# A 31-tap convolution split into even and odd tokens, three half-length products in place of one, in a kernel of two transformer blocks

**Profiler page.** One profiled execution on the slowest core, in us unless ns is written; L12 is line 12 of the kernel. 1 busy time (PEld: TensorE's weight loads), 2 busy tenths in 40 slices (PEclk: granted clock), 3 DMA queues, 4 the chain that ended last, 5 costly groups with the idle time before them and its releaser, 6 DMA issues.

```text
span 1634.2 us, 19145 instructions
## 1 busy us (share of the span) xinstructions
PE 1597.6 (98%) x7642; PEld 1272.4 (78%) x7642; DVE 978.5 (60%) x1421; ACT 752.7 (46%) x1050; POOL 23.7 (1%) x44
## 2 busy tenths in 40 slices
PE   5999999999999999999999989999999999999998
PEld 2888767677788888888878866787888888888886
DVE  5877778787886566645755544465456544444223
ACT  4788665755554333333355654345334333333212
POOL 0000000000000000000000000000000000000000
PEclk9999999999999999999999999999999999999999
DMA  9344456563233322333212211222223323223321
GB/s 390 128 144 170 154 194 190 192 193 128 92 102 103 103 92 90 103 104 96 94 54 91 68 62 52 90 78 77 91 90 103 103 91 103 91 94 99 103 90 52
DMA packets 54104, 185.75 MB, mean 114 GB/s; under 512 B 7392, under 2 KB 7392, under 8 KB 53120
## 3 DMA queue, kind: packets, MB, share of 16 engines
q1 hardware_dynamic: 47472, 152.70, 29.1%
q0 software_dynamic: 5104, 18.72, 3.6%
q10 hardware_dynamic: 1440, 13.11, 1.9%
HBM read 173.91 MB, written 2.10 MB: 108 GB/s over the span
## 4 chain that ended last, share of the span: by engine, by line
PE 89%; DVE 5%; ACT 2%; DMA 2%; issue 1%; ACTq 0%; DVEq 0%
PE banks L1784 24%; PE banks L1785 24%; PE banks L1786 24%; PE banks L1919 3%; PE banks L2288 2%; PE banks L2290 2%; PE banks L2289 2%; DMA mod<-modr 2%; DVE w_lo L1015 1%; PE banks L2129 1%; ACT w_hi L473 1%; PE banks L2143 1%; PE banks L2177 0%; PE banks L1803 0%; PE banks L2083 0%
## 5 line engine op out<-in xcount | busy, mean ns | idle before, releaser
L1784 PE MATMUL banks<-h_hi,w_hi 128*128 128x512 f32 x1344 | 530.4, 395 | 4.8 <-DVE M L1553 2.7
L1785 PE MATMUL banks<-h_lo,w_hi 128*128 128x512 f32 x1344 | 525.1, 391 | 0.0
L1786 PE MATMUL banks<-h_hi,w_lo 128*128 128x512 f32 x1344 | 524.9, 391 | 0.0
L1015 DVE TENSOR_TENSOR w_lo<-raw,w_hi 128x1024 fp32r<-128x1024 f32 (+1 forms) x274 | 324.7, 1192 | 265.7 <-ACT w_hi L473 265.2
L473 ACT ACTIVATE w_hi<-raw 128x1024 fp32r<-128x1024 f32 (+1 forms) x274 | 280.2, 1026 | 159.6 <-PE banks L2290 76.9
L1784 PEld LDWEIGHTS banks<-h_hi,w_hi 128*128 128x128 f32 x1344 | 253.5, 189 | 67.2 <-issue 9.1
L1786 PEld LDWEIGHTS banks<-h_hi,w_lo 128*128 128x128 f32 x1344 | 253.4, 189 | 54.0
L1785 PEld LDWEIGHTS banks<-h_lo,w_hi 128*128 128x128 f32 x1344 | 253.5, 189 | 51.1 <-issue 0.2
L1784 PE MATMUL banks<-y_hi,w_hi 128*128 128x512 f32 x192 | 75.4, 393 | 0.0
L1786 PE MATMUL banks<-y_hi,w_lo 128*128 128x512 f32 x192 | 74.7, 389 | 0.0
L1785 PE MATMUL banks<-y_lo,w_hi 128*128 128x512 f32 x192 | 74.7, 389 | 0.0
(11 more groups left out here) (411 smaller groups left out, 2237.3 us busy)
## 6 DMA issues: line engine op xcount, KB each, us to landing
raw<-weights SPq DMA_DIRECT2D x263, 512.0 KB, 3.5
mraw<-modt POOLq DMA_DIRECT2D x32, 512.0 KB, 4.1
mod<-modr ACTq DMA_DIRECT2D x4, 2048.0 KB, 22.4
rep<-U SPq DMA_DIRECT2D x96, 64.9 KB, 2.4
raw<-weights SPq DMA_DIRECT2D x16, 256.0 KB, 3.2
rep<-U SPq DMA_DIRECT2D x32, 64.8 KB, 2.1
X<-x_in ACTq DMA_DIRECT2D x2, 1024.0 KB, 6.6
out<-Xt SPq DMA_DIRECT2D x8, 256.0 KB, 2.0
```

The lines of the kernel that those rows point to most:

```text
L1015: tt(slot(w_lo, c, 0, w), slot(raw, c, 0, w), slot(w_hi, c, 0, w).bitcast(F32), ALU.subtract).then_inc(S["lo"], 1)
L1784: mm(o, wh, r_hi, start=start, stop=False)
L1785: mm(o, wh, r_lo, start=False, stop=False)
L1786: return mm(o, wl, r_hi, start=False, stop=stop)
```

**Starting point.**

| | before |
|---|---|
| time, median of 3 runs | 1636.33 us (1633.75 to 1636.61) |
| the profiled execution | 1635.51 us |
| its span | 1634.2 us |
| TensorE (PE) busy | 1597.6 us, 98% |
| VectorE (DVE) busy | 978.5 us, 60% |
| ScalarE (ACT) busy | 752.7 us, 46% |
| mean granted TensorE clock | 0.993 of full speed |

**Computes.**

```python
def depthwise_conv(u, w, b, pad):
    y = lax.conv_general_dilated(
        u, w[:, None, :].astype(u.dtype), window_strides=(1,), padding=(pad,),
        dimension_numbers=("NWC", "WIO", "NWC"), feature_group_count=u.shape[-1])
    return y + b.astype(u.dtype)

def conformer_conv(va, vg, p):
    u = va * jax.nn.sigmoid(vg)
    u = depthwise_conv(u, p["conv_w"], p["conv_b"], CONV_PAD)
    return jax.nn.silu(layernorm(u, p["ln_g"], p["ln_b"]))

def even_mixer(h, h0, p):
    z = h @ p["w_in"]
    va, vg, ga, xb, gb = jnp.split(
        z, [W_CONV, 2 * W_CONV, 3 * W_CONV, 3 * W_CONV + W_LRU], axis=-1)
    y_a = conformer_conv(va, vg, p) * jax.nn.silu(ga)
    y_b, hT = rglru_branch(xb, p, h0, True)
    y_b = y_b * jax.nn.silu(gb)
    return jnp.concatenate([y_a, y_b], axis=-1) @ p["w_out"], hT
```

**Patch.** The 31 taps are taken apart by parity. With E and O the even and odd tokens, and A and B the even and odd taps, an output of either parity is one common product, (A + B) on E, and one product of a difference of tokens: A on the odd tokens less the even ones, B on odd tokens shifted by one less the even ones. Each of the three has 256 columns and four steps instead of eight. `U` is written with its tokens apart by parity; VectorE makes the two differences in the context heads, the GpSimd queue stores the three halves in the scratch tensor `halves`, and SyncE loads them from there into one `rep`. The common product goes to bank 2, the others to the halves of bank 3; ScalarE evicts the common product, VectorE adds it to both, and VectorE sums the taps.

```diff
@@ program
-    U = p("U", (NT + 1) * UW)
+    U = p("U", (NT + 1) * UW + 16)
-    rep = [p(f"rep{k}", 4 * RW) for k in range(2)]
+    rep = p("rep", 4 * 3 * RW)
+    halves = nc.dram_tensor("halves", (NT, 32, 4, 3, HW), F32, kind="Internal").ap()
+    odd_d, tap_sum, both = p("odd_d", HW), p("tap_sum", T), p("both", TH)
+    def by_parity(t):
+        return t.rearrange("p (t two) -> p two t", two=2)
+    def split_tokens(t):
+        return t.rearrange("p (two w) -> p two w", two=2)[:, :, 0:TH]
@@ sp
         def replicas(i):
-            e.wait_ge(S["uu"], i + 1)
-            if i > 1:
-                e.wait_ge(S["mm"], C["cw", i - 2] + 1)
-            for j in range(4):
-                for s in range(4):
-                    n = T + 7 if s < 3 else T + 6
-                    e.dma_start(rep[i % 2][32 * s:32 * s + 32, j * RW:j * RW + n],
-                                U[32 * j:32 * j + 32, (i + 1) * UW + 8 * s:(i + 1) * UW + 8 * s + n]).then_inc(s_rep[i % 2], 16)
+            e.wait_ge(S["halves"], 128 * (i + 1))
+            if i:
+                e.wait_ge(S["mm"], C["cw", i - 1] + 1)
+            n = TH + 3
+            for s in range(4):
+                e.dma_start(rep[32 * s:32 * s + 32, :].rearrange("p (q w) -> p q w", w=RW)[:, :, 0:n],
+                            halves[i].rearrange("p j q w -> p (j q) w")[:, :, 4 * s:4 * s + n]).then_inc(s_rep, 16)
-            if WHOLE[c]:
-                replicas(NAMES[c][1])
+            if c >= 2 and WHOLE[c - 2]:
+                replicas(NAMES[c - 2][1])
@@ pool
             e.dma_start(mod_slot(n), modt[n, :, :]).then_inc(s_mraw[n % MOD_RING], 16)
+            if 0 < n <= NT:
+                e.wait_ge(S["uu"], n)
+                for j in range(4):
+                    lanes = slice(32 * j, 32 * j + 32)
+                    e.dma_start(halves[n - 1][:, j, 0:2, :], U[lanes, n * UW:(n + 1) * UW].rearrange("p (q w) -> p q w", w=HW)).then_inc(S["halves"], 16)
+                    e.dma_start(halves[n - 1][:, j, 2, :], odd_d[lanes, :]).then_inc(S["halves"], 16)
@@ act
         def convolved(i):
             product("cw", i)
-            fn(tile(U, i, T, UW), bank(3), ACT.Identity, bias=cb2[:, i:i + 1]).then_inc(S["cpe"], 1)
+            if i:
+                e.wait_ge(S["csum"], i)
+            fn(both[:, :], bank(2, TH), ACT.Identity, bias=cb2[:, i:i + 1]).then_inc(S["cpe"], 1)
@@ dve
+        def differences(i):
+            even, odd = U[:, (i + 1) * UW:(i + 1) * UW + HW], U[:, (i + 1) * UW + HW:(i + 2) * UW]
+            if i:
+                e.wait_ge(S["halves"], 128 * i)
+            own.wait()
+            own.did(tt(odd_d[:, :], U[:, (i + 1) * UW + HW + 1:(i + 2) * UW + 1], even, ALU.subtract))
+            own.wait()
+            tt(odd, odd, even, ALU.subtract).then_inc(S["uu"], 1)
@@ dve, context heads
             product("va", i)
-            stt(tile(U, i, T, UW, UW + HALO), tg[:, :], 1.0, bank(0), ALU.add, ALU.mult).then_inc(S["uu"], 1)
+            own.did(stt(split_tokens(U[:, (i + 1) * UW + HALO // 2:(i + 1) * UW + HALO // 2 + 2 * HW + 2]), by_parity(tg[:, :]), 1.0,
+                        by_parity(bank(0)), ALU.add, ALU.mult))
+            differences(i)
@@ dve, token heads
+        def tap_sums(i):
+            c = C["cw", i]
+            e.wait_ge(s_raw[c % RING], 16 * (c // RING + 1))
+            if i:
+                e.wait_ge(S["mm"], C["cw", i - 1] + 1)
+            tt(tap_sum[:, :], slot(raw, c, 0, T), slot(raw, c, T, T), ALU.add).then_inc(S["sga"], 1)
         def convolved(i):
             e.wait_ge(S["cpe"], i + 1)
-            if i:
-                e.wait_ge(S["csum"], i)
+            own.did(tt(by_parity(tile(U, i, T, UW)), bank(3).rearrange("p (two t) -> p two t", two=2),
+                       both[:, :].rearrange("p (a t) -> p a t", a=1).to_broadcast([P, 2, TH]), ALU.add))
+            own.wait()
             tt(csum[:, :], csum[:, :], tile(U, i, T, UW), ALU.add).then_inc(S["csum"], 1)
             e.wait_ge(S["sgat"], i + 1)
-            stt(tile(sga, i), tile(sga, i), 1.0, bank(2), ALU.add, ALU.mult).then_inc(S["sga"], 1)
+            stt(tile(sga, i), tile(sga, i), 1.0, bank(2), ALU.add, ALU.mult)
+            tap_sums(i)
@@ pe, token heads
             c = ready("ga", i)
             if i:
                 e.wait_ge(S["sga"], i)
+                e.wait_ge(S["cpe"], i)
             blocks(bank(2), c, h_hi, h_lo).then_inc(S["mm"], 1)
...
-            e.wait_ge(s_rep[i % 2], 256 * (i // 2 + 1))
+            e.wait_ge(s_rep, 64 * (i + 1))
             if i:
-                e.wait_ge(S["cpe"], i)
-            for step in range(8):
-                for j in range(4):
-                    a = j * RW + step
-                    last = mm(banks[32 * j:32 * j + 32, 3 * 512:4 * 512], slot(raw, c, (8 * j + step) * 32, 32), rep[i % 2][:, a:a + T],
-                              start=step == 0, stop=step == 7)
+                e.wait_ge(S["csum"], i)
+            for q, o in ((1, 3 * 512), (2, 3 * 512 + TH), (0, 2 * 512)):
+                if q == 0:
+                    e.wait_ge(S["sga"], i + 1)
+                for step in range(4):
+                    for j in range(4):
+                        a, w = (3 * j + q) * RW + step, (4 * j + step) * 32
+                        taps = tap_sum[:, w:w + 32] if q == 0 else slot(raw, c, (q - 1) * T + w, 32)
+                        last = mm(banks[32 * j:32 * j + 32, o:o + TH], taps, rep[:, a:a + TH], start=step == 0, stop=step == 3)
             last.then_inc(S["mm"], 1)
```

More of the change, by code:

```diff
@@ L22 @@
 EPS = 1e-6
-RW = T + 8
+TH = T // 2
+HW = UW // 2
+RW = TH + 4
 FFN_TILES = 22
@@ L132 @@
     "norm_t norm_hi norm_lo xp conv uhi ulo gread e2 mv sq thr scan sig uu "
-    "tgt sgb sgat sga cpe csum yact ybhi yblo ymu usum usq yln ysil yga yhi yalo res xsq xsum "
+    "tgt sgb sgat sga halves cpe csum yact ybhi yblo ymu usum usq yln ysil yga yhi yalo res xsq xsum "
     "lpad lcp dhi dsub dlo gsil gy gyhi gylo osq osum rbs "
@@ L228, in program @@
     s_mod0 = [ctx.enter_context(nc.semaphore(f"s_mod0_{j}")) for j in range(4)]
-    s_rep = [ctx.enter_context(nc.semaphore(f"s_rep{s}")) for s in range(2)]
+    s_rep = ctx.enter_context(nc.semaphore("s_rep"))
     s_mraw = [ctx.enter_context(nc.semaphore(f"s_mraw{s}")) for s in range(MOD_RING)]
@@ L294, in program @@
     place = {qk: n for n, qk in enumerate(first)}
-    u3 = U[:, :].rearrange("p (f w) -> p f w", w=UW)
+    u3 = U[:, 0:(NT + 1) * UW].rearrange("p (f w) -> p f w", w=UW)
     s1, s2, sqa, sqb = (at(f"s_{n}", T, limit // 32 * 32 - 2 * K * (n + 1)) for n in range(4))
@@ L1214, in dve @@
         e.wait_ge(S["norm_lo"], 2 * NT)
-        own.did(e.memset(u3[:, :, 0:HALO], 0.0))
-        own.did(e.memset(u3[:, :, HALO + T:UW], 0.0))
+        own.did(e.memset(u3[:, :, 0:HALO // 2], 0.0))
+        own.did(e.memset(u3[:, :, HALO // 2 + TH:HW + HALO // 2 + 1], 0.0))
+        own.did(e.memset(u3[:, :, HW + HALO // 2 + 1 + TH:UW], 0.0))
+        own.did(e.memset(U[:, (NT + 1) * UW:], 0.0))
         own.did(e.memset(ctx_state, 0.0))
         own.did(e.memset(csum[:, :], 0.0))
-        for k in range(2):
-            own.did(e.memset(rep[k][96:128, :].rearrange("p (j w) -> p j w", w=RW)[:, :, T + 6:T + 7], 0.0))
         own.wait()
@@ L2361, in lay_out @@
     cw = a["ev_conv_w"][0]
-    taps = np.zeros((NT, 4, 32, 4, 8, 32), np.float32)
+    taps = np.zeros((NT, 4, 32, 2, 4, 4, 32), np.float32)
     for n in range(CONV_K):
         for q in range(32):
-            taps[:, n // 8, q, :, n % 8, q] = cw[n].reshape(NT, 4, 32)[:, :, q]
+            taps[:, n // 8, q, n % 2, :, n // 2 % 4, q] = cw[n].reshape(NT, 4, 32)[:, :, q]
     taps = taps.reshape(NT, P, CW)
```

**Effect.** The edit cost 2.8% of the run time.

| | before | after |
|---|---|---|
| time, median | 1635.99 us (4 runs, 1633.75 to 1636.61) | 1680.96 us (4 runs, 1679.78 to 1681.32) |
| ratio to before, 95% interval | | 1.0276 (1.0261 to 1.0291) |
| span of the profiled execution | 1634.2 us | 1678.3 us |
| TensorE busy | 1597.6 us, 98% | 1603.1 us, 96% |
| VectorE / ScalarE busy | 978.5 / 752.7 us | 995.6 / 752.1 us |

What follows compares the result with a forecast made beforehand. The prediction took the delayed `ga`, waiting on the convolution's eviction in a shared bank, to decide each head's time: 27 - 1.8 + 1 + 9 = 35 us, giving 1671 us, 1656 to 1683 in 8 of 10; slower 0.94.

Steps and rivals of the forecast that it cites:

- The ring of waits: Token heads: `ga` waits for the preceding convolution's eviction, gates come at 269.7 instead of 265.8, recurring: 7 x 3.9 = 27 us.
- The differences of tokens ahead of the first `xb` product: Before the first `xb`: the differences were forecast to cost about 1 us.
- The half clock: TensorE stands 5 to 6 us per head, then runs at half clock: some 1.5 us lost, in six heads 9.
- the last convolution: End of the token heads: the last convolution was forecast to give back 1.8 us.
- The columns saved: Convolution on TensorE: a quarter fewer columns, 7.0 to about 5.3 us; eight heads give 14 us were TensorE the bound.
- The prediction's other outcome: Token heads: eviction comes before TensorE reaches `ga`, the 14 us are kept, ending at 1623 us; faster was given 0.04.
- The rivals: Rest of the change as cause: with the wait alone, time within 3 us of 1636 us; no chance given.

**Why the prediction was right, and which term was too small.**

The main cause is the new wait of the `ga` product on the eviction of the preceding convolution: the common product of the convolution is put into bank 2, the output buffer of TensorE that `ga` uses, and `ga` may not overwrite it before ScalarE has read it. Added alone to the kernel before, with nothing else of the change, that wait took it from 1636.3 to 1679.2 us, 42.9 us more; with the change whole and only the eviction moved ahead, into the head of its own convolution, the time was 1632.0 us. The kernel with the change took 1681.0 us, 45.0 us more than before. The prediction named this wait and forecast 1671 us, within 1656 to 1683; the measured time lies 2 us under the upper end, and most of the 10 us between forecast and result lies in one term of the sum that was too small.

Point by point:

- **The ring of waits, 7 x 3.9 = 27 us.** Predicted was a delay of 3.9 us that returns in each of seven heads. It held. The step was to ask not how long `ga` waits once, but whether the wait closes on itself: the eviction stands on ScalarE behind the short convolution, that behind the scans and gates, those behind `gx`, and `gx` behind `ga`. With most of TensorE's idle time ahead of `ga` (its stand) filled by matmuls whose result nothing uses, so that the clock stayed up, a head took 30.2 us against 26.3, 3.9 us more, and the whole kernel 1662.8 us, 26.6 us more than before. The forecast without its term for the clock was 27 - 1.8 + 1 = 26.2 us.
- **The differences of tokens ahead of the first `xb` product, about 1 us.** TensorE's wait there went from 1.0 to 2.0 us.
- **The half clock, 9 us: the term that was too small, 15 us measured.** The prediction put 1.5 us on each of six stands. That price was read from a stretch of 3 us at clock 0.50 in the trace before, and 1.5 us is what such a stretch loses; but the half clock there went on past the end of the stretch that was asked for (the third number from the end of each row here is PEclk, the granted clock):

```profile
958.00:961.00 3.00, 3.00 (x12) 2.36 (x11) 1.22 (x1) 2.75 (x3) 0.00 (x0) 0.74 0.00 0
```

  A mean of 0.74 over these 3 us is another 1.6 us at half clock (an estimate), so the same trace, read on, gives about 2.3 us per stand, 16 in seven. In the kernel with the change the half clock lasted up to 5.5 us: 13 matmuls 0.43 us apart instead of 0.23, 13 x 0.20 = 2.6 us. And it followed every stand, not six of seven: a head took 32.4 us against 30.2 with the stand filled, 2.2 x 7 = 15 us. Filling the stand took 18.1 us off in all, from 1681.0 to 1662.8 us. Of the 17.6 us between the two profiled executions 15.0 lie up to the last convolution and 2.6 behind the token heads, at two places that the change does not touch. There the clock fell with the change and not with the stand filled (two stretches with the change, then the second place with the stand filled):

```profile
828.50:833.00 4.50, 4.41 (x17) 3.49 (x16) 3.80 (x9) 1.83 (x4) 0.00 (x0) 0.62 0.26 66
861.50:867.50 6.00, 6.00 (x17) 4.21 (x18) 1.49 (x1) 3.83 (x5) 0.00 (x0) 0.72 0.01 4
844.50:850.50 6.00, 5.79 (x23) 4.24 (x24) 1.65 (x2) 3.93 (x6) 0.00 (x0) 1.00 0.04 15
```

  In the kernel before it fell at the second of them too (0.72 over 817 to 823 us), so these 2.6 us are not counted as a price of the stands. Of the clock gate the Trainium skill says, in "TensorE: Matmul & The Clock Gate", section "HAM oscillation — how this bites in real kernels", that a kernel with a wait in every tile can start each tile cold again. The trace of the kernel with the change agrees: the granted clock was 0.50 to 0.68 over the 4.5 to 5.5 us behind each of the seven stands.
- **The columns saved, 14 us if TensorE set the pace.** The convolution did fall from 7.1 to 5.4 us, but it lies beside the ring, so the time went into a longer stand: 5.4 us with the change, 3.9 us with the wait alone and the long convolution. Only the last convolution, which no `ga` follows, gave its 1.7 us back.
- **The prediction's other outcome, 1623 us if the eviction came in time.** Too low. With the eviction moved ahead the kernel took 1632.0 us, 4.3 us less than before and not 14: the chain of ScalarE and VectorE, 26.0 us per head in the kernel before, was only 0.3 us shorter than TensorE's head, and with that chain setting the pace a head fell only to 25.8 us.

The rivals, smaller matmuls, the traffic through the scratch tensor and the added VectorE work, are ruled out as causes of the slowdown by the 1632.0 us, since all of them were in that kernel. They may still cost something there: in two of its seven heads ScalarE stood over 1 us for a late weight load, 26.7 us per head against 25.2 to 25.9, and the reason for it stays open.

**What to carry to other kernels.**

Before two results share a bank, look up where in the program the first one's reader stands, not how long it takes: a reader that comes late in a fixed instruction list hands its whole wait to the bank's next writer, and where that writer feeds the reader's own predecessors the delay returns in every round. If the bank has to be shared, move the reader ahead; here one instruction moved into an idle stretch was worth 49 us. Price a stand of TensorE with the matmuls that follow it, read to the end of the half clock, and not with the idle time alone.

**What the runs showed of the hardware that was not expected.**

Stands of 3.9 us were followed by the half clock too: in the kernel with the wait alone the clock was 0.50 to 0.66 over the 4.5 to 4.8 us behind each. In the kernel with the change, stands all of 5.4 us cost unequal amounts: heads took 32.9 and 31.9 us in turn (209.43, 242.35, 274.24, 307.18, 339.10 us), and `ga` with `gx` took 11.0 or 10.0 us accordingly. So the price of equal stands is not one number, and a mean over several is needed. With the stand filled to 1.1 us the clock stayed at 1.00, though the filling matmuls did nothing for the result. Behind the token heads the same instructions met either clock: behind a stand of 0.8 us and a group of small matmuls, 2.4 us long, it fell to half in the kernel before and in the kernel with the change (0.72 over 6 us in each), and stayed at 1.00 in the kernel with the stand filled. What decides there is not shown.
